# Scan outputs block by block, layer norm by chunk and by token block, and two embedding pieces ahead

## The diff under test

ScalarE takes each block's scan output between the gate sigmoids; TensorE puts the transposes of the last frames (`tails`) ahead of those of block 1's output. VectorE makes five more taps behind block 0 and eight instead of six ahead of the last scaling, and finishes chunks 0 and 1 before 2 and 3. The embedding pieces use PSUM bank 4 from the second on; two come ahead of the mean, the third behind it, the other three behind the variance. Mean, subtraction, square (now on ScalarE) and variance go by chunk and share bank 3; ScalarE takes the root out of PSUM with scale and bias. Behind it reciprocal, scaling, gain, sigmoid (which applies gain and bias itself) and product go by token block, and the output projection waits by token block. The core of the diff:

```diff
-        PL_BANK = (3, 4, 3, 4, 3, 4)
+        PL_BANK = (3, 4, 4, 4, 4, 4)
...
-                    ("o_mm", NB), ("mixc_ready", H), ("out_mm", 6), ("out_mm", 6), ("pl_mm", 6)]
+                    ("o_mm", NB), ("mixc_ready", NB), ("out_mm", 6), ("out_mm", 6), ("pl_mm", 6)]
...
             turn_outputs(0)
-            turn_outputs(1)
 
             pe.wait_ge(S["g_ready"], NB)
             for s_, lo in enumerate((PAD + SEQ - PAD, UP - PAD)):
                 for cc in range(H):
                     t = tr(ps[0:PAD, 3 + s_, cc * P:(cc + 1) * P], U[:, cc, lo:lo + PAD], ident)
             t.then_inc(S["tail_mm"], 1)
+            turn_outputs(1)
...
                 if i >= 2:
-                    pe.wait_ge(S["pl_ready"], i - 1)
+                    pe.wait_ge(S["pl_ready"], i)
                 row_block(pTc, wple[:, :, n * W:(n + 1) * W], b, PL_BANK[i], range(2), 1).then_inc(S["pl_mm"], 1)
 
-            for i in range(6):
-                per_layer(i)
-
-            pe.wait_ge(S["pl_ready"], 5)
-            pe.wait_ge(S["conv_ready"], H)
+            per_layer(0)
+            per_layer(1)
+            pe.wait_ge(S["pl_ready"], 1)
             for cc in range(H):
+                pe.wait_ge(S["conv_ready"], cc + 1)
                 t = mm(ps[:, 3, 0:T], ones, cacc[:, cc, 0:T], start=(cc == 0), stop=(cc == H - 1))
             t.then_inc(S["mean_mm"], 1)
-
-            pe.wait_ge(S["pl_ready"], 6)
-            pe.wait_ge(S["csq_ready"], 1)
+            per_layer(2)
+
+
+            pe.wait_ge(S["csub_ready"], H)
             for cc in range(H):
-                t = mm(ps[:, 4, 0:T], ones, csq[:, cc, :], start=(cc == 0), stop=(cc == H - 1))
+                pe.wait_ge(S["csq_ready"], cc + 1)
+                t = mm(ps[:, 3, 0:T], ones, csq[:, cc, :], start=(cc == 0), stop=(cc == H - 1))
             t.then_inc(S["var_mm"], 1)
+            for i in range(3, 6):
+                per_layer(i)
...
-                    if b == 0 and n == 0:
-                        for k in range(4, DC - 1):
-                            pe.wait_ge(S["mixc_ready"], k - 3)
-                            row_block(mixT, wout[n], b, X_BANK[b][n], [k], DC - 1)
-                        pe.wait_ge(S["mixc_ready"], H)
-                    ks = range(DC - 1 if b == 0 and n == 0 else 4, DC)
-                    row_block(mixT, wout[n], b, X_BANK[b][n], ks, DC - 1).then_inc(S["out_mm"], 1)
+                    if n == 0:
+                        pe.wait_ge(S["mixc_ready"], b + 1)
+                    row_block(mixT, wout[n], b, X_BANK[b][n], range(4, DC), DC - 1).then_inc(S["out_mm"], 1)
...
+            gate_sigmoid(0)
+            scan_out(0)
+            gate_sigmoid(1)
+            head_root(0)
+            scan_out(1)
+            gate_sigmoid(2)
+            head_root(1)
+            scan_out(2)
+            head_root(2)
...
             act.wait_ge(S["gated"], NB)
-            for i in range(6):
-                per_layer(i)
-            act.wait_ge(S["cvar"], 1)
-            fn(croot, croot, ACT.Sqrt).then_inc(S["csqrt"], 1)
+            per_layer(0)
+            per_layer(1)
             for cc in range(H):
-                act.wait_ge(S["cn_ready"], cc + 1)
-                fn(csq[:, cc, :], cacc[:, cc, 0:T], ACT.Sigmoid).then_inc(S["csig_ready"], 1)
+                act.wait_ge(S["csub_ready"], cc + 1)
+                fn(csq[:, cc, :], cacc[:, cc, 0:T], ACT.Square).then_inc(S["csq_ready"], 1)
+            per_layer(2)
+            act.wait_ge(S["eps_ready"], 1)
+            act.wait_ge(S["var_mm"], 1)
+            fn(croot, ps[:, 3, 0:T], ACT.Sqrt, scale=1.0 / W, bias=eps_col).then_inc(S["csqrt"], 1)
+            for b in range(NB):
+                act.wait_ge(S["cx_ready"], b + 1)
+                cols = slice(b * P, b * P + ROWS[b])
+                for cc in range(H):
+                    ins = fn(csq[:, cc, cols], cacc[:, cc, cols], ACT.Sigmoid, scale=pcol(R_LG + cc, 1),
+                             bias=pcol(R_LBI + cc, 1))
+                ins.then_inc(S["csig_ready"], 1)
+                if b < 2:
+                    per_layer(3 + b)
+            per_layer(5)
...
             over_root(0)
+            taps(5)
             gated(1)
...
-            taps(6)
+            taps(8)
             outputs_gain(2)
+
+            taps(CW * 2 - taps_made[0] - taps_made[1], 2)
             taps(CW * H - sum(taps_made))
...
+            for cc in range(H):
+                V.scalar_tensor_tensor(out=cv[:, cc, :], in0=ps[:, 3, 0:T], scalar=-1.0 / W, in1=cv[:, cc, :],
+                                       op0=ALU.mult, op1=ALU.add).then_inc(S["csub_ready"], 1)
+            dve.wait_ge(S["csub_ready"], H)
             dve.wait_ge(S["csqrt"], 1)
...
+            for b in range(NB):
+                cols = slice(b * P, b * P + ROWS[b])
+                n = ROWS[b]
+                link(V.reciprocal(croot[:, cols], croot[:, cols]))
+                V.tensor_tensor(cv[:, :, cols], cv[:, :, cols],
+                                croot[:, cols].unsqueeze(1).broadcast_to([P, H, n]), ALU.mult
+                                ).then_inc(S["cx_ready"], 1)
+                dve.wait_ge(S["cx_ready"], b + 1)
+                for cc in range(H):
+                    ins = V.tensor_scalar(mixT[:, 4 + cc, cols], cv[:, cc, cols], pcol(R_LG + cc, 1),
+                                          pcol(R_LBI + cc, 1), ALU.mult, ALU.add)
+                ins.then_inc(S["cn_ready"], 1)
+                dve.wait_ge(S["cn_ready"], b + 1)
+                dve.wait_ge(S["csig_ready"], b + 1)
+                V.tensor_tensor(mixT[:, 4:8, cols], mixT[:, 4:8, cols], csq[:, :, cols], ALU.mult
                                 ).then_inc(S["mixc_ready"], 1)
```

More of the change, by code:

```diff
@@ L175, in program @@
         lst, lblk, lcode = sm(LIST), sm(LIST), sm(LIST)
-        ss_half = sm(1)
+        ss_half, eps_col = sm(1), sm(1)
         cur, curg, curw = blocks(sm(NB * 2)), blocks(sm(NB * 2)), blocks(sm(NB * 2))
@@ L289, in program @@
             "um_mm", "st_ready", "o_mm", "osq_ready", "gated", "hvar", "hsqrt", "mixa_ready", "mixa_mm", "mixa_copied",
-            "conv_ready", "mean_mm", "csq_ready", "var_mm", "cvar",
-            "csqrt", "cn_ready", "csig_ready", "mixc_ready", "tail_mm", "tail_ready",
+            "conv_ready", "mean_mm", "csub_ready", "csq_ready", "var_mm", "eps_ready",
+            "csqrt", "cx_ready", "cn_ready", "csig_ready", "mixc_ready", "tail_mm", "tail_ready",
             "out_mm", "x2_ready", "pl_mm", "pl_ready", "xn2_ready", "xt2_mm", "lg_mm", "top_ready",
@@ L692, in turn_rows @@
                 pe.wait_ge(S["x2_ready"], 2 * b + 2)
+                if b == 0:
+                    pe.wait_ge(S["pl_ready"], 6)
                 for c in range(DC):
@@ L1024, in _, with gate_sigmoid @@
             keys(2)
-            for b in range(NB):
+            def gate_sigmoid(b):
                 act.wait_ge(S["proj_mm"], 19 + b + 1)
@@ L1028, in _, with scan_out @@
                          ).then_inc(S["gsig_ready"], 1)
-            for b in range(NB):
+            def scan_out(b):
                 act.wait_ge(S["o_mm"], b + 1)
@@ L1038, in _, with head_root @@
                 ins.then_inc(S["osq_ready"], 1)
+            def head_root(b):
                 act.wait_ge(S["hvar"], b + 1)
                 fn(hrs[:, b * H:(b + 1) * H], hrs[:, b * H:(b + 1) * H], ACT.Sqrt).then_inc(S["hsqrt"], 1)
+            gate_sigmoid(0)
[7 more added lines that the diff above has]
+            head_root(2)
             act.wait_ge(S["tail_mm"], 1)
@@ L1260, in _ @@
             V.memset(hss, 0.0).then_inc(S["hss_ready"], 1)
+            V.memset(eps_col, EPS).then_inc(S["eps_ready"], 1)
             zero_rest(X2[:, 2, :]).then_inc(S["zero_ready"], 1)
@@ L1522, in _ @@
             dve.wait_ge(S["mean_mm"], 1)
-            link(V.scalar_tensor_tensor(out=cv, in0=ps[:, 3, 0:T].unsqueeze(1).broadcast_to([P, H, T]),
-                                        scalar=-1.0 / W, in1=cv, op0=ALU.mult, op1=ALU.add))
             dve.wait_ge(S["tail_mm"], 1)
-            V.tensor_tensor(csq, cv, cv, ALU.mult).then_inc(S["csq_ready"], 1)
-            dve.wait_ge(S["var_mm"], 1)
-            V.tensor_scalar(croot, ps[:, 4, 0:T], 1.0 / W, EPS, ALU.mult, ALU.add).then_inc(S["cvar"], 1)
+            for cc in range(H):
+                V.scalar_tensor_tensor(out=cv[:, cc, :], in0=ps[:, 3, 0:T], scalar=-1.0 / W, in1=cv[:, cc, :],
+                                       op0=ALU.mult, op1=ALU.add).then_inc(S["csub_ready"], 1)
+            dve.wait_ge(S["csub_ready"], H)
             dve.wait_ge(S["csqrt"], 1)
[L1531 to L1539, removed]
+            for b in range(NB):
[13 more added lines that the diff above has]
+                V.tensor_tensor(mixT[:, 4:8, cols], mixT[:, 4:8, cols], csq[:, :, cols], ALU.mult
                                 ).then_inc(S["mixc_ready"], 1)
```

## What the kernel has to compute

```python
proj = h @ w_in                     # q, f, i, g (512 each), u_a, u_b (512 each)
f = lb_h + (1.0 - lb_h) * sigmoid(heads(fz))
o, s_new = _hgrn2_scan(heads(q), log(f), 1.0 - f, heads(inp), s0, chunk)
o = _rmsnorm(o, hgrn_norm)          # per head of 128
o = o * silu(g)                     # group A of the mix, 512 channels

u = u_a * sigmoid(u_b)
c = causal_depthwise_conv(u, conv_w, width=31) + conv_b
c = silu(_layernorm(c, conv_ln_g, conv_ln_b))      # over the 512 channels: group B

x = x + concat([o, c]) @ w_out
x = x + _moe(_rmsnorm(x, norm_ffn), ...)           # top 4 of 32 experts, f32 weights
x = x + sigmoid(_rmsnorm(x, norm_ple) @ w_ple_gate) * (pe @ w_ple)
```

## Baseline

| | us |
|---|---|
| median of 3 runs (lowest, highest) | 1198.41 (1197.83, 1199.07) |
| the profiled execution: its own time | 1199.4 |
| its span in the trace | 1197.6 |
| TensorE busy in the span | 1101.8 (92%) |
| VectorE busy | 388.3 (32%) |
| ScalarE busy | 236.5 (20%) |
| mean granted TensorE clock | 0.982 |

### One profiled run, no edit

One profiled execution on the slowest core, in us unless ns is written; L12 is line 12 of the kernel. 1 busy time (PEld: TensorE's weight loads), 2 busy tenths in 40 slices (PEclk: granted clock), 3 DMA queues, 4 the chain that ended last, 5 costly groups with the idle time before them and its releaser, 6 DMA issues.

```text
span 1197.6 us, 14635 instructions
## 1 busy us (share of the span) xinstructions
PE 1101.8 (92%) x5855; PEld 448.8 (37%) x5872; DVE 388.3 (32%) x842; ACT 236.5 (20%) x380; POOL 25.3 (2%) x18
## 2 busy tenths in 40 slices
PE   6999787699999999999989898989898989898987
PEld 5775444333333333333323232323232323232333
DVE  4689676721303222121212121303030303030234
ACT  3531313412020201111111111020202020202035
POOL 1500000100000000000000000000000000000000
PEclk9999898799999999999999999999999999999999
DMA  9913302599999999999999999999999999999951
GB/s 267 385 48 143 145 23 87 235 392 429 427 428 427 428 427 428 429 429 429 428 429 428 428 427 428 427 428 428 428 429 428 428 429 429 429 428 427 428 202 40
DMA packets 44172, 430.78 MB, mean 360 GB/s; under 512 B 4861, under 2 KB 9045, under 8 KB 19471
## 3 DMA queue, kind: packets, MB, share of 16 engines
q1 hardware_dynamic: 40856, 428.83, 86.1%
q10 hardware_dynamic: 3287, 1.54, 0.5%
HBM read 428.53 MB, written 1.83 MB: 359 GB/s over the span
## 4 chain that ended last, share of the span: by engine, by line
PE 65%; DMA 28%; DVE 4%; ACT 2%; issue 1%; SPq 0%; ACTq 0%; DVEq 0%
PE ps L818 29%; DMA ring<-in_w_gate_up 24%; PE ps L837 7%; PE ps L504 7%; PE ps L494 5%; PE ps L778 5%; PE ps L745 4%; DMA ring<-in_w_down 3%; PE ps L755 2%; PE ps L528 1%; PE ps L508 1%; PE ps L827 1%; PE ps L747 1%; PE ps L802 1%; DMA acc<-in_x_prompt 1%
## 5 line engine op out<-in xcount | busy, mean ns | idle before, releaser
L818 PE MATMUL ps<-ring,arena 128*64 128x512 f32 x1536 | 349.5, 598 | 12.7 <-DMA ring<-in_w_gate_up 12.7
L837 PE MATMUL ps<-ring,arena 128*64 128x512 f32 x768 | 173.7, 597 | 20.7 <-ACT arena L1151 10.8
L818 PEld LDWEIGHTS ps<-ring,arena 128*64 128x64 f32 x1536 | 102.6, 136 | 221.9 <-issue 196.4
L818 PE MATMUL ps<-arena 128*64 128x512 f32 x512 | 116.8, 598 | 1.9 <-DMA arena<-in_w_gate_up 1.9
L1771 DVE TENSOR_TENSOR acc<-ps,acc 128x512 f32<-128x512 f32 x64 | 44.3, 691 | 208.4 <-PE ps L778 208.4
L837 PEld LDWEIGHTS ps<-ring,arena 128*64 128x64 f32 x768 | 52.2, 136 | 124.5 <-issue 90.9
L504 PE MATMUL ps<-ring,arena 128*128 128x512 f32 x192 | 87.1, 609 | 6.3 <-DVE arena L1539 6.3
L1657 DVE CAST arena<-cst 96x128 bf16 (+1 forms) x17 | 3.8, 222 | 267.5 <-PE ps L818 267.5
L1151 ACT COPY arena<-ps 128x512 f32<-128x512 f32 x32 | 18.8, 586 | 328.5 <-PE ps L827 328.5
L494 PE MATMUL ps<-arena,ring 128*128 128x288 f32 x256 | 65.7, 416 | 0.4 <-DVE arena L1292 0.4
L837 PE MATMUL ps<-arena 128*64 128x512 f32 x256 | 58.3, 597 | 8.0 <-DMA arena<-in_w_down 5.5
(11 more groups left out here) (282 smaller groups left out, 797.2 us busy)
## 6 DMA issues: line engine op xcount, KB each, us to landing
ring<-in_w_gate_up SPq DMA_DIRECT2D x96, 2048.0 KB, 32.4
ring<-in_w_down SPq DMA_DIRECT2D x48, 2048.0 KB, 33.3
arena<-in_w_gate_up SPq DMA_DIRECT2D x32, 2048.0 KB, 33.0
arena<-in_w_down SPq DMA_DIRECT2D x16, 2048.0 KB, 32.9
ring<-in_w_in SPq DMA_DIRECT2D x5, 2048.0 KB, 21.8
ring<-in_w_out SPq DMA_DIRECT2D x2, 2048.0 KB, 16.4
ring<-in_w_ple_gate SPq DMA_DIRECT2D x2, 2048.0 KB, 34.0
ring<-in_w_in SPq DMA_DIRECT2D x2, 1024.0 KB, 10.2
```

What stands on the lines that cost most here:

```text
L818: t = mm(ps[h * 64:h * 64 + 64, G + 2 * e + g, :], xT[:, 2 * kk + c, e * 64:e * 64 + 64], w[:, c, lo:lo + 512], start=False, stop=(kk == 3 ...
L837: t = mm(ps[n * 64:n * 64 + 64, PP + e, :], hidT[:, 4 * e + c, half * 64:half * 64 + 64], w[:, c, n * 512:(n + 1) * 512], start=(half == 0 ...
```

## Expected

VectorE, owing convolution taps, then TensorE, waiting for the layer norm, were taken to bound the kernel where the change acts. Scan and mean 12, norm 2.5, clock 0.5: 15 us off, so 1183.4 us, range 1178.5 to 1189.5.

## Timing with the edit

Change in run time: -1.1%.

| | before | changed |
|---|---|---|
| median, us (lowest, highest, runs) | 1198.72 (1197.83, 1199.07, 4) | 1185.81 (1182.59, 1189.72, 4) |
| ratio, with its 95% interval | | 0.989 (0.9872 to 0.9908) |
| the profiled execution: own time, span | 1199.4, 1197.6 | 1189.72, 1187.9 |
| mean granted TensorE clock | 0.982 | 0.983 |

The change takes 12.9 us off (1198.72 - 1185.81). The executions of the changed kernel lie 7.1 us apart, those of the kernel before 1.2 us. The profiled one, of 1189.72 us, is the slowest of them; a second set of runs gave a trace of an execution of 1182.97 us.

A forecast was written before the change was run, and what follows sets the result against it.

The forecast's parts named there:

- The loop of experts passes an earlier start on to the end: Expert loop: DMA share 1.01, TensorE busy 783 of 825 us, so a loop starting earlier ends as much earlier.
- The mean, TensorE's sum over the channels, starts 12 us sooner, at 160.9: Scan to layer norm: shorter waits and four embedding pieces out of the way bring the mean from 172.84 to 160.9.
- The last tap: VectorE's convolution in the scan: with outputs taken block by block, it comes near 159.3 instead of 171.6 us.
- From the mean to the product of the output projection: Layer norm, mean to first output product: 15.05 us before, net 2.5 us saved.
- the first block was ready: Layer norm: 9.2 us to the first ready block, reading the chain through.
- the two pieces in TensorE's order took back: Before the output product: the last two embedding pieces wait for copies behind the sigmoids, 3.3 us back.
- The clock: Output product after the wait, granted 0.88: a shorter wait may give back 0 to 3 us, counted as 0.5.
- The activation table loads: ScalarE: about two extra loads, 1.28 us each, fall in its idle time.

## Afterwards

### Why the prediction was right, and where its sum was off

The main cause: ScalarE took the first scan output only behind the last gate sigmoid, and the engines behind it stood idle. VectorE, with convolution taps still to do, waited 8.85 us and later 3.58, and TensorE waited 5.21 and 3.10 us for the scaled outputs. With the scan outputs taken block by block, VectorE's waits became none and 1.46 us, and TensorE's 1.07 in all. With that part of the change alone the kernel took 1190.39 us, 8.3 less than the 1198.67 before; with the norm and embedding part alone it took 1198.65, ratio 0.9996 (0.9986 to 1.0006). Together they measured 1185.81 and, in a second set, 1184.74. So the second part is worth nothing by itself. With it alone the last taps, at 171.6 us, still hold the mean, and what it does gain (2.2 us at the first block's residual) is lost behind: 1.2 us from there to the expert loop, in a stretch where the mean granted clock was 0.75 for 0.80 before, and 1.3 from the loop to the end. Behind the scan part, which brings the last tap to 161.4 us, it is worth 4.6 to 5.7.

Two traces of the changed kernel are compared, the slower (an execution of 1189.72 us) and the quicker (1182.97). Point by point, against the forecast of 1183.4 us:

- The loop of experts passes an earlier start on to the end: right. From its first product to the end it was 966.1 us before, 967.5 and 967.5 in the two traces after.
- The mean, TensorE's sum over the channels, starts 12 us sooner, at 160.9: right, and for the reason given; it was 160.67 in the slower trace and 157.28 in the quicker, which has a lead of 2.34 us over the slower within the first 21 us that the change doesn't explain. The last tap came at 161.4 us, not at 159.3, in the slower trace, because 1.46 of the 3.58 us of waiting remained; this cost nothing there, since TensorE, with two embedding pieces, came to the mean no sooner.
- From the mean to the product of the output projection a net 2.5 us less than 15.05: this term was mis-sized. It measured 15.67 and 15.30 us, so nothing was saved. The new form of the norm does save: with all pieces ahead of the mean the stretch was 11.03 us. But the first block was ready 10.9 us behind the mean's start, not 9.2: the four sigmoids of a block take 1.65 us and hold VectorE 0.63, and the first subtraction came 1.48 us behind the last tap, when the whole mean was done. And the two pieces in TensorE's order took back 4.8 us, not 3.3; the first of them took 2.87 us, at a granted 0.67, where the one before it took 1.88. With the two pieces moved behind the first token block, the product started 10.93 us behind the mean.
- The start of that product was the wrong place to count, too. What comes next is VectorE adding the first block to the residual, in two halves. The first half came 20.98 us behind the mean before, 20.82 and 20.81 in the two traces after, and 20.92 with all pieces ahead: in the new form VectorE's own norm work and fills hold it, and not the product. The second half ended 25.10 us behind the mean before, 24.86 and 23.16 after, 22.21 with all pieces ahead. So at that point the form of the norm saves 2.9 us, and the pieces behind the mean cost 1.0 to 2.7 of the 5.2 us that they give at the mean.
- The clock, counted with 0.5 us for a shorter wait: mis-sized, and the reason was another. The product took 16.19 us before, at a granted 0.86, and 15.33 (0.91) and 14.00 (1.00) after; behind a wait that was only shortened, to 4.91 us, it took 16.71 (0.83). What helped were the pieces that stand in the gap. In the slower trace the 0.86 us were lost again: from the second half of that residual to the loop it took 34.83 us for 33.58 before, and 33.30 in the quicker. The Trainium skill, in "TensorE: Matmul & The Clock Gate", section "Part 1: The HAM clock gate (the "warmup" mystery)", says that an idle TensorE falls back to half its clock and that the number of slow products from a cold start varies between runs of one kernel. The traces agree on the first, with 0.83 to 0.86 behind 4.9 to 6.3 us of idleness; on the second they show the like in mid-kernel, 15.33 against 14.00 us for the same code.
- The activation table loads would fall in idle time: right. Two more of 1.28 us stand in the scan, and VectorE's gate behind the last sigmoid waited 0.15 us. The Trainium skill, in "ScalarE: Activation LUTs", section "What ACT_TABLE_LOAD costs", gives a load of about 1.28 us, which is what the trace has, and a further 1.38 us of draining with every switch, which it doesn't: the load at 134.10 us is followed by its sigmoids at 135.39.

The sum thus came out at 12.9 us for 15, inside the range: 2.5 us for the norm were not there at the product. That it came so near is in part luck. The two traces, against the one before, begin the loop 11.2 and 17.8 us sooner and have spans 9.7 and 16.4 us shorter; which execution is looked at moves the answer by more than the terms in question.

How the worth divides, by medians: 8.3 us for the scan part, 2.3 more for the form of the norm with all pieces ahead of the mean (1190.39 to 1188.09), and 2.3 or 3.4 more for moving pieces behind the mean (1188.09 to 1185.81 or 1184.74). The executions of neighbouring steps overlap in both of the last two, so only their sum is near to clear of the noise: ratio 0.992 to 0.9954 for the scan part alone, 0.9872 to 0.9908 and 0.9877 to 0.9922 for the whole.

### What to carry to other kernels

Work taken off one engine's path pays only once the other engine that meets it at the same wait has been brought forward too: the second part of this change gave nothing alone and some 5 us behind the first. When pieces of filler are moved in front of a product that waits, trace both orders through, that of the engine that computes them and that of the engine that empties their bank; each copy that stands behind someone else's work holds the next piece, and the next consumer as well. Count a gain at the consumer that comes last, and not at the start of the product: here VectorE's own work held the first half of the residual in both traces, though the product had started late. And a gap filled on TensorE can be worth more than the piece itself: the product behind took 14.00 to 15.96 us with pieces in the gap, and 16.19 to 16.71 without. How much of it a single execution gets isn't fixed.

### What the runs showed of the hardware

The changed kernel, with shorter waits of TensorE, varies more than the one before: 1.2 us between four executions before (3.4 between thirteen), 7.1 and 6.9 us between four after. The same two rows of the same kernel, in two executions, took 15.33 and 14.00 us (product of the second half, granted 0.91 and 1.00) and 2.77 and 1.46 us (second gather, six records each). In the kernel before the rows behind long waits are slow; that this is why its executions agree is only argued, and the changed kernel with its last two pieces behind the first token block had four executions within 0.7 us. Of the 2.34 us by which two executions already differ at 21 us, 0.90 are the landing of the input; the rest is one product of 16 records, 5.55 against 4.15 us at a granted clock of 1.00 in both, and is not explained.
